# The rests of rounded weights: formed by GpSimd alone, or by GpSimd and VectorE in turn

### What does this kernel compute?

```python
h = rmsnorm(x, norm_pre[l])
u = h @ w_in[l]
...
gates = jax.nn.sigmoid(_cols(u, offs, 'merge_gate', 'merge_gate').astype(F32)).reshape(bsz, s_len, N_BRANCH, D_MODEL)
...
for n, y in enumerate(branches):
    merged = merged + gates[:, :, n] * (y @ w_br[l, n].astype(F32))
...
proj = h @ w_in
...
mk, mv = jnp.split(mem_h @ w_mkv, 2, axis=-1)
```

### Which lines change?

Each piece of a unit has 512 columns. Pieces with an even number are subtracted on GpSimd as before, those with an odd number on VectorE. VectorE waits for ScalarE's rounding of that piece and raises a semaphore of its own; the products wait for the semaphore of the engine that formed the piece. This holds for all units of both blocks.

```diff
+        self.split_too = core.sig("unit_split_by_vector")
...
         @self.core.section.gpsimd
         def _(pool):
             for (at, rows), token in zip(now, rounded):
-                pool.wait_ge(*token)
-                nc.gpsimd.tensor_tensor(low[:, at:at + 512], raw[:, at:at + 512], high[:, at:at + 512], ALU.subtract
-                                        ).then_inc(*self.split.up())
-                for row in rows:
-                    self.ready[(n,) + row] = self.split.now()
+                if at // 512 % 2 == 0:
+                    pool.wait_ge(*token)
+                    nc.gpsimd.tensor_tensor(low[:, at:at + 512], raw[:, at:at + 512], high[:, at:at + 512], ALU.subtract
+                                            ).then_inc(*self.split.up())
+                    for row in rows:
+                        self.ready[(n,) + row] = self.split.now()
+
+        @self.core.section.vector
+        def _(dve):
+            for (at, rows), token in zip(now, rounded):
+                if at // 512 % 2:
+                    dve.wait_ge(*token)
+                    nc.vector.tensor_tensor(low[:, at:at + 512], raw[:, at:at + 512], high[:, at:at + 512], ALU.subtract
+                                            ).then_inc(*self.split_too.up())
+                    for row in rows:
+                        self.ready[(n,) + row] = self.split_too.now()
```

### What does the profiler show before the change?

The page is one execution under the profiler, slowest core; times in us unless marked ns, Lnnn a source line. Parts: engine busy times, 40 slices in busy tenths (PEclk is TensorE's granted clock), DMA queues, the critical chain, the costliest instruction groups (busy, mean ns, idle before and its releaser), DMA issues. The chain is left out here.

```text
span 2112.2 us, 28990 instructions
## 1 busy us (share of the span) xinstructions
PE 1938.6 (92%) x11853; PEld 1463.9 (69%) x11853; DVE 757.4 (36%) x1496; ACT 665.2 (31%) x1242; POOL 577.9 (27%) x437
## 2 busy tenths in 40 slices
PE   6989989989999999999898968989898999999997
PEld 4779877778888777877777856987696444444442
DVE  4456552244322332323323124141314334333433
ACT  4532232223214444444343225353513111111110
POOL 2242233225553532274234344243210000000000
PEclk9999999999999999999999988999997999999999
DMA  5221121113223200252122220222118999999994
GB/s 151 63 65 40 41 69 60 41 60 91 74 66 101 61 21 21 62 198 90 59 74 86 65 78 1 61 81 80 40 42 363 370 411 418 416 420 418 420 419 186
DMA packets 132346, 310.65 MB, mean 147 GB/s; under 512 B 15201, under 2 KB 103025, under 8 KB 107633
## 3 DMA queue, kind: packets, MB, share of 16 engines
q1 hardware_dynamic: 132208, 308.73, 39.2%
HBM read 306.61 MB, written 2.10 MB: 146 GB/s over the span
## 5 line engine op out<-in xcount | busy, mean ns | idle before, releaser
L318 POOL TENSOR_TENSOR unit_low<-unit_ring,unit_high 128x512 fp32r<-128x512 f32 x332 | 435.0, 1338 | 776.6 <-ACT unit_high L311 776.6
L355 PE MATMUL dense<-hT,unit_high 128*128 128x512 f32 x656 | 275.1, 419 | 26.8 <-POOL unit_low L318 11.8
L356 PE MATMUL dense<-hT,unit_high 128*128 128x512 f32 x656 | 263.8, 402 | 0.0
L357 PE MATMUL dense<-hT,unit_low 128*128 128x512 f32 x656 | 263.2, 401 | 0.0
L391 PE MATMUL dense<-unit_high,hT 128*128 128x256 f32 x832 | 241.9, 291 | 3.7 <-DVE hT L2695 3.1
L392 PE MATMUL dense<-unit_low,hT 128*128 128x256 f32 x832 | 237.7, 286 | 0.0
L393 PE MATMUL dense<-unit_high,hT 128*128 128x256 f32 x832 | 237.6, 286 | 0.0
L311 ACT CAST unit_high<-unit_ring 128x512 fp32r<-128x512 f32 x332 | 185.7, 620 | 79.9 <-PE dense L357 38.0
L391 PEld LDWEIGHTS dense<-unit_high,hT 128*128 128x128 f32 x832 | 162.1, 195 | 11.3 <-DVE hT L2695 3.5
L355 PEld LDWEIGHTS dense<-hT,unit_high 128*128 128x128 f32 x656 | 128.9, 197 | 59.1 <-issue 17.4
L392 PEld LDWEIGHTS dense<-unit_low,hT 128*128 128x128 f32 x832 | 162.0, 195 | 0.6 <-issue 0.5
(11 more groups left out here) (583 smaller groups left out, 3296.8 us busy)
## 6 DMA issues: line engine op xcount, KB each, us to landing
expert_ring<-w_exp_gate SPq DMA_DIRECT2D x64, 1024.0 KB, 9.6
expert_ring<-w_exp_up SPq DMA_DIRECT2D x64, 1024.0 KB, 10.3
expert_ring<-w_exp_down SPq DMA_DIRECT2D x64, 1024.0 KB, 9.2
unit_ring<-w_in SPq DMA_DIRECT2D x55, 1024.0 KB, 5.3
unit_ring<-w_br SPq DMA_DIRECT2D x16, 512.0 KB, 6.4
unit_ring<-w_mkv SPq DMA_DIRECT2D x8, 1024.0 KB, 5.8
x<-x SPq DMA_DIRECT2D x8, 512.0 KB, 4.9
w_out_raw<-w_out SPq DMA_DIRECT2D x4, 1024.0 KB, 10.2
```

The source lines that it names most:

```text
L318: nc.gpsimd.tensor_tensor(low[:, at:at + 512], raw[:, at:at + 512], high[:, at:at + 512], ALU.subtract).then_inc(*self.split.up())
L355: nc.tensor.matmul(out, high[:, k, c], rh, start=(k == 0), stop=False)
L356: nc.tensor.matmul(out, high[:, k, c], rl, start=False, stop=False)
L357: last = nc.tensor.matmul(out, low[:, k, c], rh, start=False, stop=(k == kd - 1))
```

### How long did it take before?

| | |
|---|---|
| time, median of 3 runs | 2108.31 us (2107.5 to 2109.67) |
| time of the profiled execution | 2113.94 us |
| its span | 2112.2 us |
| mean granted TensorE clock | 0.959 of full |
| TensorE (matmuls) busy | 1938.6 us, 92% of the span |
| VectorE busy | 757.4 us, 36% |
| ScalarE busy | 665.2 us, 31% |
| GpSimd busy | 577.9 us, 27% |
| DMA, mean over the span | 147 GB/s |

### Did it help?

New time over old: 1.0088, so slower.

The kernel became slower: 2128.43 us, the median of 4 runs (2118.09 to 2133.71), against 2108.99 us before in the same comparison. The ratio is 1.0088, with a 95% interval of 1.0065 to 1.0111.

A forecast was written before the change was run, and what follows sets the result against it. The prediction took TensorE to bound the first 1,560 us. Saving 3 to 6 us of waits against 5 to 9 us of exposed delay summed to about +3 us: 2111 us, range 2102 to 2123.

The forecast's parts named there:

- GpSimd was not the limit: First 1,560 us: GpSimd idles 777 us before its subtractions, waiting for ScalarE's rounding; late rests cost TensorE 11.8 plus 0.4 us.
- the prediction wrote 2097: Strongest case for a faster kernel: all 12.2 us of TensorE's waits go and VectorE's additions hide, giving 2097 us.
- that 3 to 6 us of those waits would go: TensorE's waits for late rests: 3 to 6 us go; the remainder ends with ScalarE's rounding or the landing, which stay.
- the added work: VectorE's queue gets 166 subtractions, at 798 to 1383 ns by the nearest rows, so 132 to 230 us more work.
- the step that sized the exposed delay: 11 to 17 new VectorE subtractions fall into chains TensorE waits for, about 0.5 us exposed each: 5 to 9 us.

### Why was the prediction wrong?

**The measured outcome and its cause.** The change made the kernel 0.9% slower (2128.43 against 2108.99 us). The larger part of the loss comes about because VectorE, which works in order, now waits for ScalarE's rounding, and then subtracts, ahead of steps that other engines need. With VectorE's share confined to the first nine units, 18 of 166 subtractions, the kernel took 2120.93 us, 12.7 us more than before. With 18 subtractions of the same shape at the same places that don't wait for ScalarE, it took 2110.28 us, not to be told from before (ratio 0.9996 to 1.0022). With the waits alone, at all 166 places, and no subtraction on VectorE, it took 2118.60 us, 10.5 us more than before. The later units cost 9.8 us by themselves, and for these the cause is not shown.

**Right: GpSimd was not the limit.** It idled 777 us in front of its subtractions, so splitting them could remove only the 12.2 us in which TensorE waited for rests. (Taken from the 2108.3 us before, that gives 2096 us; the prediction wrote 2097.)

**Wrong: that 3 to 6 us of those waits would go.** They grew, from 11.8 to 13.7 us at the main product line, and the longest stayed at 7.1 us. What TensorE waits for is the first rest of a unit, and that still takes one rounding and one GpSimd subtraction (1294 ns in the median, as before with 1292 ns), and near 110 us the rounding itself came 5.0 us later (it starts at 113.31 us, against 108.31 us before).

**Right: the added work.** The prediction took 798 and 1383 ns as bounds for a subtraction on VectorE and 132 to 230 us in all; it was 1162 ns and 191 us.

**Wrong: the step that sized the exposed delay.** The prediction saw that each subtraction makes VectorE wait for ScalarE. It held that VectorE would wait there for the product anyway, and put the cost at 11 to 17 places with 0.5 us each, 5 to 9 us. The first nine units alone, with 18 of the 166 subtractions, cost 12.7 us. The prediction counted the places as if they were independent, and they were not. The rounding that a subtraction waits for stands in ScalarE's queue behind an activation that waits for VectorE's previous convolution. That closes a loop between the two queues, and a loop has a period: 7.08 us in the trace, from one convolution to the next, where TensorE makes a product in 6.32 us. VectorE, 5.0 us late at the first convolution of this stretch (81.34 instead of 76.34 us, behind a rounding that ScalarE had queued behind other work), falls further behind and can't catch up: two convolutions with their products ready ran 3.00 us apart before and 6.11 us apart after. With the waits alone the period was 6.1 us, the two were 5.08 us apart, and about half of the early delay was there. TensorE doesn't wait in every turn of the loop; it waits where it needs what VectorE's convolutions lead to. From 70 us to the first product of the delta branch's scores it waited 2.2 us for squared keys, where there had been no wait, 6.8 instead of 3.1 us for the copy of the transposed keys (`delta_k`), and 6.6 instead of 4.7 us for GpSimd's rests. At that product it was 9.9 us late.

**The granted clock adds to it.** From 70 us to that product TensorE's waits grew by 7.3 us (9.0 to 16.3), and its busy time grew by 2.6 us (59.7 to 62.3) at a mean granted clock of 0.91 instead of 0.98. When TensorE came back from the gaps it ran part of the time at the lower of its two levels, 1.2 instead of 2.4 GHz: behind its wait of 2.2 us, from 86 to 89 us, the granted clock was 0.50. No term of the prediction stood for that.

**The place, not the number.** With all 166 subtractions moved behind the reading of the product, the first product of the scores started at 138.68 us, against 138.60 us before and 148.50 us with the change. That trace was 3.1 us ahead of before's at 70 us, so some 3 us of the early delay remained, out of 10. But that kernel took 2173.74 us, since TensorE then waited 54.7 us (29.6 + 25.1) for rests that VectorE formed too late. On an in-order engine a subtraction put early waits for its input, and one put late is waited for.

**What stays open.** The later units cost 9.8 us by themselves (2117.96 us with VectorE's share from the tenth unit on). In that kernel's trace the largest waits of TensorE are close to before's, and its mean granted clock is 0.952 against 0.959. Where the lower clock comes from there was not found, nor how the later loss divides into waits and work. An estimate: the waits alone, at all places, cost 10.5 us, of which 4.9 us had arisen by the first product of the scores in their one trace; that would leave 5 to 6 us of the later loss to waits. Nor is it known what the longer executions of the changed kernel add, since both of its traces are of executions of 2118 us.

### What carries over to other kernels?

Before a step is moved to an engine with idle time, ask what it waits for and what stands behind it in the new queue: on an in-order engine its wait becomes the wait of everything behind it. If the input comes from a third engine that itself waits for the new host, work out the period of that loop from the rows and compare it with the pace of the engine that sets the time, and with the pace at which the new host used to catch up. Idle time in front of an operation shows that the engine is free, not that the place in its queue is.

### What did the runs show of the hardware?

**When VectorE and GpSimd both subtract, the one that comes second takes longer.** VectorE's subtraction of two SBUF tiles took 0.67 us at least and 1353 ns in the median; GpSimd's kept its median, 1294 ns against 1292 ns before, but its mean rose from 1338 to 1397 ns. In the timeline of the changed kernel GpSimd starts first, at 79.60 us for 1.26 us; VectorE starts at 80.08 us and ends at 81.41 us, 0.55 us after GpSimd. Of GpSimd's 166 subtractions 87 met one of VectorE's and had started first; their median is 1292 ns. In 35 VectorE's had started first, and their median is 1736 ns. Moved behind the reading, away from the rounding that releases GpSimd's, VectorE's took 684 ns in the median. The Trainium skill, page "SBUF — State Buffer", section "Who interferes with whom", says that a VectorE instruction with two SBUF inputs contends with a GpSimd instruction that reads SBUF, and that the one issued first holds the shared ports while the other blocks. By that rule, this trace agrees: GpSimd's kept its 1292 ns where it had started first and took 1736 ns where VectorE's was under way, and VectorE's took 1353 ns against 684 ns. Splitting the pieces between these two engines releases both at nearly the same moment, 0.5 us apart in that timeline, so for most of the pieces the two halves did not run side by side.

**Executions of one program differ by 0.8%, and the longer ones had a lower granted clock.** Nine executions of the changed kernel took 2118.08 to 2135.36 us. Of the first four, the one at 2118.09 us had a mean granted clock of 0.961, and the three at 2128.35 to 2133.71 us had 0.953 to 0.955; of the other five, the one at 2118.08 us had 0.960 and the four at 2127.39 to 2135.36 us had 0.949 to 0.956. What lowers the clock in some of them is not shown. The time of one profiled execution therefore understated the loss: 4 us between the two traces, 19.4 us between the medians.
